# Heads 2 to 7: low queries meet a block of high keys, forget sums and cleared rows, and the matmul with the selector goes

## The chip, the cores and the metric

The kernel runs on all 8 cores of one Trainium2 chip. Every core runs the same program on its own rows: 128 of the 1024 prompt positions and 10 of the 64 sample positions, with no traffic between cores. The metric is the device time in microseconds of the slowest core.

## What is computed

One layer of a hybrid trunk. The part that matters here is the attention with forgetting: a head's score is the scaled product of query and key, plus a running sum of log forget values of the query's position less that of the key's position, masked causally, then softmax and the product with the values.

```python
def fox_attention(q, k, v, c_q, c_k, q_pos, k_pos):
    s = jnp.einsum('bqhd,bkhd->bhqk', q, k, preferred_element_type=jnp.float32) * ATTN_SCALE
    decay = jnp.transpose(c_q, (0, 2, 1))[..., :, None] - jnp.transpose(c_k, (0, 2, 1))[..., None, :]
    s = jnp.where(k_pos[None, :] <= q_pos[:, None], s + decay, NEG)
    p = jax.nn.softmax(s, axis=-1)
    return jnp.einsum('bhqk,bkhd->bqhd', p.astype(v.dtype), v)

def mixer_layer(...):
    proj = rmsnorm(x, norm_g) @ w_in
    q, k, v, g_a, f_pre, cb, cc, ch, g_c = jnp.split(proj, SPLIT_POINTS, axis=-1)
    ...
    logf = jax.nn.log_sigmoid((f_pre + b_f).astype(jnp.float32))
    c = jnp.cumsum(logf, axis=1)
    ...
    mix = jnp.concatenate([rmsnorm(att, att_g) * jax.nn.silu(g_a),
                           rmsnorm(z, conv_g) * jax.nn.silu(g_c)], axis=-1)
    out = x + mix @ w_out
```

There are 8 heads of 64 dimensions, 1024 prompt positions, and 64 sample positions that also see 1024 cached ones. The term of the query's own position is the same along a row of scores, so softmax does not need it: only minus the key's sum is added.

## The kernel before

Products are made in float32r, a form in which a float32 value is split into a high and a low part. Queries and keys are held that way. `kt[:, i, :]` is the key block of head `i`, 128 rows by 1024 positions: for an even head rows 0 to 63 are the high part and rows 64 to 127 the low part, for an odd head the halves are swapped (`HALVES` gives the pair of halves). `qp_hi[:, i, :]` has the high part of the query in both halves, `qp_lo[:, i, :]` has the low part in the half where the high keys are, and zeros in the other. So `qp_hi` against `kt` gives high times high plus high times low, and `qp_lo` against `kt` gives low times high.

The negated forget sums of the keys stand in `neg_ct`, 16 rows for the 8 heads (high and low parts), the other 112 rows cleared by GpSimd (line 769). A third matmul with the selector `sel[:, i, :]`, which is one in the rows of head `i`, adds them to the scores. So in `score(i)` (lines 1287 to 1308) each half of 512 positions takes three matmuls, lines 1303, 1304 and 1305, and the second half a short one with the causal mask (line 1307). `score(i)` waits for `exp_made`, since the scores go to a pair of PSUM banks that an earlier head must have left.

The program has one stream for each engine, written by hand, and semaphores between them. The first 155 us are projections. Then TensorE (PE) goes, in this order: `turn_c` (sums transposed into `neg_ct`), the cached keys `ckt` (line 1268), `score_sample`, `score(0)`, `score(1)`, `turn_sample`, `weigh_sample(0)` with the cached values `cv` (line 1337), `turn_p(0)` (line 1319), and for head `i` from 2 to 7: `score(i)`, at `i` = 2 `weigh_sample(1)`, at `i` = 3 the transpose of the sample's output `o_s` (line 1415), from 3 on a `weigh` (line 1356), from 4 on an `out_z` (line 1371), and `turn_p(i - 1)`. After the heads come the rest of the weighing and the output projection (line 1371 again).

VectorE (DVE) does for each head `top` (line 1027, the row maximum), `scale_p` (lines 1033 and 1034) and `p_first` (line 1042, half of the transposed weights from PSUM), and `put_att` and `put_z` between. ScalarE (ACT) does `soft` (line 689, exponential), `p_second` (line 698), and once `o_s` (line 724).

SyncE (SP) issues all loads and stores in one order. Near the attention stage that order is: `cv`, weight blocks 26 and 27, stores of keys and values, the residual rows into `y_out` (line 494), three small stores (lines 496, 498, 499), and then weight blocks 28 to 31 (line 434), which only the last projection reads. Each DMA raises a semaphore by 16 when it has landed.

Of the kernel before, what the change touches and what calls it, by code (L numbers as in the profile page):

```python
# [78 lines left out]
def build(nc, x_tiles, x_rows, x_own, w_kvf, w_blocks, small, squares, masks, cached_kt, cached_v,  # L79
          cached_lf, y_t, k_own, v_own, lf_own, k_new, v_new, lf_new, last_u):  # L80
    ctx = ExitStack()
    with ctx:
# [115 lines left out]
        cv = put("cv", [P, PB, AD], F32)  # L198
        sel = put("sel", [P, NH, P], F32R)
        neg_ct = put("neg_ct", [P, NB * P], F32R)  # L200
# [16 lines left out]
        assert spot[0] <= x_at + KD * 2 * P * 4  # L217
        put, spot = region(x_at + KD * 2 * P * 4)
        ckt = put("ckt", [P, CJ, PAST], F32)
        y_out = put("y_out", [P, NOUT, YC], F32)  # L220

# [17 lines left out]
        cache_lf_loaded = sem("cache_lf_loaded")  # L239
        residual_loaded = sem("residual_loaded")  # L240
        k_stored = sem("k_stored")
        v_stored = sem("v_stored")
# [53 lines left out]
        neg_c_made = sem("neg_c_made")  # L296
        sel_made = sem("sel_made")
        c_turned = sem("c_turned")
        c_cleared = sem("c_cleared")
        c_taken_act = sem("c_taken_act")  # L300
        c_taken_dve = sem("c_taken_dve")
# [83 lines left out]


        C_GROUPS = [(8, 12, 0, False), (12, 16, 1, True), (16, 17, 2, False), (0, 4, 0, True), (4, 8, 1, True)]
        S_BANK = 5
# [8 lines left out]
        def _(sp):  # L397
# [23 lines left out]
            def load_block(b):  # L421
                i = slot(b)
                if b >= SLOTS:
                    sp.wait_ge(*block_used(b - SLOTS))
                elif i < RAW:
                    sp.wait_ge(w_low_made, KD)
                elif i == RAW:
                    sp.wait_ge(w_low_made, RAW + 1)
                elif i == RAW + 1:
                    sp.wait_ge(w_low_made, RAW + 1)  # L430
                    sp.wait_ge(x_low_made, 2)
                elif i > RAW + 1:
                    sp.wait_ge(own_normed, 1)
                sp.dma_start(block(b), w_blocks[b]).then_inc(block_loaded[i], 16)

            sp.dma_start(small_f[:, :], small).then_inc(small_loaded, 16)
# [50 lines left out]
            load_block(NOWN + 2)  # L487

            sp.wait_ge(k_gained, 2)
# [9 lines left out]
            sp.dma_start(lf_new, lf[0:NS, NEW, :]).then_inc(lf_stored, 16)  # L499
            for b in range(NOWN + 4, NOWN + NOUT):  # L500
                load_block(b)
            for j in range(0, NOUT, 2):
                sp.wait_ge(y_made, min(j + 2, NOUT - 1))
                if j + 2 == NOUT:
                    sp.wait_ge(y_last_made, 1)
                sp.dma_start(y_t[:, j:j + 2, :], y_out[:, j:j + 2, :]).then_inc(y_stored, 16)
# [232 lines left out]
        def _(pool):  # L739
# [28 lines left out]
            pool.wait_ge(chunk_made, 3 * NT)  # L768
            pool.memset(neg_ct[:, :].bitcast(F32), 0.0).then_inc(c_cleared, 1)
            fold(a_sq, a_folded, a_squared)  # L770
            for n in range(NOUT - 1):
# [6 lines left out]
        def _(dve):  # L778
# [153 lines left out]
            for p in range(2, LAST):  # L932
# [8 lines left out]
                else:  # L941
                    x_low(p + 1)
                    if p == 6:
                        dve.wait_ge(q_high_made, 1)
                        dve.wait_ge(pads_made, 7)
                        for odd, (r, _) in enumerate(HALVES):
                            ins = dve.tensor_tensor(qp_lo[r, odd:NH:2, :], q_f[r, :, 0:P], qp_hi[r, odd:NH:2, :].bitcast(F32),
                                                    ALU.subtract)
                        ins.then_inc(q_ready, 1)
# [55 lines left out]
            for half in range(2):  # L1005
                first_of = sel_s[:, half * QS:P:QUAD].bitcast(F32)
                ins = dve.tensor_copy(sel[:, half:NH:2, :], first_of.unsqueeze(2).to_broadcast([P, CJ, P]))
            ins.then_inc(sel_made, 1)
# [113 lines left out]
        def _(pe):  # L1122
# [142 lines left out]
            for half in (1, 0):  # L1265
                pe.wait_ge(cache_k_loaded[half], 16)
                for j in range(CJ):
                    pe.matmul(ps[j * QUAD:(j + 1) * QUAD, S_BANK + half, :], qs[:, j, :], ckt[:, j, half * 512:(half + 1) * 512],  # L1268
                              start=True, stop=True)
            for g in (3, 4):  # L1270
# [16 lines left out]
            def score(i):  # L1287
# [18 lines left out]

# [22 lines left out]
            def weigh_sample(part):  # L1329
# [4 lines left out]
                for b in range(CJ * part, CJ * part + CJ):  # L1334
                    for j in range(CJ):
                        rows_j = slice(j * QUAD, (j + 1) * QUAD)
                        pe.matmul(ps[rows_j, 2, 0:P], pt_s[:, b, rows_j], cv[:, b, j * P:(j + 1) * P], start=b == 0, stop=False)  # L1337
                if part:
# [203 lines left out]
```

## Time and profile before

| | us |
|---|---|
| median of 3 runs | 213.84 |
| lowest, highest | 213.18, 214.24 |
| the profiled execution, time | 214.3 |
| its span on the slowest core, core 0 | 212.5 |
| spans of the eight cores | 209.5 to 212.5 |
| PE busy | 202.8 (95%) |
| DVE busy | 115.3 (54%) |
| ACT busy | 89.2 (42%) |
| POOL (GpSimd) busy | 14.2 (7%) |

The span runs from the first to the last instruction of a core; 1.8 us of the profiled execution lie around it. Times in the views are microseconds from the span's start on core 0. PE's busy share is that of a pipelined engine whose ends are modelled, so the chain of work that ended last says more than the share. The granted TensorE clock of core 0 is 0.992 of full speed over the span, and full in the attention stage.

### The profile page before, as it was taken

Reading aid. Unit: us, or ns where it says so; the run is one execution under the profiler, and the core shown is the slowest. Engines: PE = TensorE matmul, PEld = TensorE weight load, DVE = VectorE, ACT = ScalarE, POOL = GpSimd, SP = SyncE. Lnnn points to the kernel's source line nnn. Section 1 sums busy time; section 2 is a strip of 40 time slices with the busy share of each in tenths; the row PEclk is TensorE's granted clock in tenths of the full one; section 3 lists DMA queues with packets and bytes.
Section 4 is the critical chain, followed back from the end, with each engine's and each line's share of the span. In section 5 each row is a group of like instructions: output and inputs, shape, how many; then the busy total and the mean of one; then the engine's idle time right before and its main releaser. Section 6 shows DMA issues by size and latency. Waiting matters only on the chain.

```text
span 212.5 us, 3851 instructions; the slowest of 8 cores (209.5 to 212.5 us)
## 1 busy us (share of the span) xinstructions
PE 202.8 (95%) x1551; PEld 193.0 (91%) x1551; DVE 115.3 (54%) x274; ACT 89.2 (42%) x168; POOL 14.2 (7%) x28
## 2 busy tenths in 40 slices
PE   8489999999999999999999999999998999999992
PEld 8489999999999999999999999999956787889991
DVE  0178649616436225695615720186946889674341
ACT  2275827465324333433434331931276363333400
POOL 3000700000000000000000002003000000001141
PEclk9969999999999999999999999999999999999999
DMA  5999795899995554254253232993989200300002
GB/s 89 261 355 320 230 312 184 247 268 324 305 305 214 201 149 147 56 190 160 90 201 99 99 103 52 265 359 113 290 318 279 118 5 0 98 4 0 3 26 82
DMA packets 12722, 36.75 MB, mean 173 GB/s; under 512 B 1696, under 2 KB 3872, under 8 KB 12576
## 3 DMA queue, kind: packets, MB, share of 16 engines
q1 hardware_dynamic: 12704, 36.51, 54.6%
q8 instruction: 12, 0.20, 0.4%
q14 instruction: 6, 0.05, 0.1%
HBM read 35.14 MB, written 1.37 MB: 172 GB/s over the span
## 4 chain that ended last, share of the span: by engine, by line
PE 91%; DMA 4%; DVE 2%; ACT 1%; SPq 0%; POOLq 0%; issue 0%
PE ps L1165 21%; PE ps L1124 15%; PE ps L1126 14%; PE ps L1125 14%; PE ps L1371 7%; DMA xr<-in_x_tiles 4%; PE ps L1356 4%; PE ps L1319 4%; PE ps L1303 2%; PE ps L1305 2%; PE ps L1304 2%; PE ps L1155 2%; PE ps L1253 1%; PE ps L1268 1%; DVE pt_s L1066 1%; PE ps L1337 0%
## 5 line engine op out<-in xcount | busy, mean ns | idle before, releaser
L1124 PE MATMUL ps<-w_hi,xh 128*128 128x320 f32 (+1 forms) x192 | 64.0, 334 | 3.5 <-DVE xh L796 3.0
L1125 PE MATMUL ps<-w_lo,xh 128*128 128x320 f32 (+1 forms) x192 | 61.9, 322 | 0.0
L1126 PE MATMUL ps<-w_hi,xh 128*128 128x320 f32 (+1 forms) x192 | 61.8, 322 | 0.0
L1124 PEld LDWEIGHTS ps<-w_hi,xh 128*128 128x128 f32 x192 | 36.6, 191 | 4.0 <-issue 3.1
L1125 PEld LDWEIGHTS ps<-w_lo,xh 128*128 128x128 f32 x192 | 36.7, 191 | 0.0
L1126 PEld LDWEIGHTS ps<-w_hi,xh 128*128 128x128 f32 x192 | 36.6, 190 | 0.0
L1165 PE MATMUL ps<-ho,ring 128*128 128x138 f32 (+1 forms) x240 | 30.4, 281 | 0.0
L1165 PEld LDWEIGHTS ps<-ho,ring 128*128 128x128 f32 x240 | 29.7, 189 | 0.0
L1165 PE MATMUL ps<-ho,w_raw 128*128 128x138 f32 (+1 forms) x144 | 18.5, 281 | 0.0
L1165 PEld LDWEIGHTS ps<-ho,w_raw 128*128 128x128 f32 x144 | 18.0, 189 | 0.0
L801 DVE SCALAR_TENSOR_TENSOR w_lo<-w_raw,small_f,w_hi 128x1032 fp32r<-128x1032 f32 (+2 forms) x9 | 11.2, 1250 | 12.0 <-ACT w_hi L529 12.0
L689 ACT ACTIVATE prob<-ps,neg_max 128x1024 f32<-128x1024 f32 x8 | 8.9, 1115 | 15.2 <-DVE neg_max L1027 15.2
L842 DVE TENSOR_TENSOR kt<-ps,kt 64x512 fp32r<-64x512 f32 x16 | 11.0, 689 | 6.9 <-ACT kt L586 6.7
L586 ACT CAST kt<-ps 64x512 fp32r<-64x512 f32 x16 | 9.3, 579 | 9.3 <-PE ps L1155 9.1
L529 ACT ACTIVATE w_hi<-w_raw,small_f 128x1032 fp32r<-128x1032 f32 (+2 forms) x9 | 9.6, 1062 | 8.3 <-DMA w_raw<-in_w_kvf 8.1
L575 ACT ACTIVATE v_sb<-ps,x_inv 128x384 f32<-128x384 f32 x8 | 4.6, 576 | 20.0 <-PE ps L1126 20.0
L791 DVE TENSOR_TENSOR xh<-xr,xh 128x1024 fp32r<-128x1024 f32 (+1 forms) x8 | 9.3, 1157 | 5.8 <-ACT xh L521 5.7
L1027 DVE TENSOR_REDUCE neg_max<-ps 128x1 f32<-128x1024 f32 x8 | 9.8, 1222 | 0.9 <-PE ps L1307 0.5
L521 ACT CAST xh<-xr 128x1024 fp32r<-128x1024 f32 (+1 forms) x8 | 7.9, 992 | 4.7 <-DMA xr<-in_x_tiles 4.7
L536 ACT ACTIVATE xt<-xt 128x1024 f32<-128x1024 f32 x8 | 8.4, 1046 | 2.4 <-DMA xt<-in_x_rows 2.4
L1319 PE MATMUL ps<-squares_f,prob 128*128 128x128 f32 x64 | 8.5, 275 | 0.4 <-DVE prob L1034 0.4
L1356 PE MATMUL ps<-pt,v_sb 128*64 128x128 f32 x128 | 8.5, 278 | 0.0
(181 smaller groups left out, 262.5 us busy)
## 6 DMA issues: line engine op xcount, KB each, us to landing
ring<-in_w_blocks SPq DMA_DIRECT2D x20, 512.0 KB, 6.2
w_raw<-in_w_blocks SPq DMA_DIRECT2D x12, 512.0 KB, 6.1
w_raw<-in_w_kvf SPq DMA_DIRECT2D x8, 516.0 KB, 10.1
xt<-in_x_rows SPq DMA_DIRECT2D x8, 512.0 KB, 4.5
xr<-in_x_tiles SPq DMA_DIRECT2D x6, 512.0 KB, 6.0
ckt<-in_cached_kt SPq DMA_DIRECT2D x2, 1024.0 KB, 10.4
cv<-in_cached_v SPq DMA_DIRECT2D x1, 2048.0 KB, 11.8
xr<-in_x_tiles SPq DMA_DIRECT2D x2, 384.0 KB, 9.7
```

What stands on the lines that cost most here:

```text
L529: act.activation(w_hi[:, k, c0:c1], w_raws[k % RAWS][:, c0:c1], ACT.Copy, scale=gx[:, k:k + 1]).then_inc(w_high_made if c1 == KVF else w_f ...
L586: ins = act.copy(kt[r, odd:NH:2, t * P:(t + 1) * P], bank[r])
L801: dve.scalar_tensor_tensor(out=w_lo[:, k, c0:c1], in0=w_raws[k % RAWS][:, c0:c1], scalar=gx[:, k:k + 1], in1=w_hi[:, k, c0:c1].bitcast(F32 ...
L842: ins = dve.tensor_tensor(kt[other, odd:NH:2, cols], bank[r], kt[r, odd:NH:2, cols].bitcast(F32), ALU.subtract)
L1027: dve.tensor_reduce(neg_max[:, i:i + 1], ps[:, s:s + 2, :].rearrange("p b n -> p (b n)"), AX, ALU.max, negate=True).then_inc(max_made, 1)
L1124: pe.matmul(out, a_hi, b_hi_, start=first, stop=False)
L1125: pe.matmul(out, a_hi, b_lo_, start=False, stop=False)
L1126: return pe.matmul(out, a_lo, b_hi_, start=False, stop=last)
L1165: m = pe.matmul(out, w[:, k, :], ho[:, k, cols], start=k == 0, stop=k == KD - 1)
L1319: m = pe.transpose(ps[:, 5 + g, n * P:(n + 1) * P], prob[:, i % 2, b * P:(b + 1) * P], ident)
L1356: m = pe.matmul(ps[r, 7, cols], v_sb[:, b, p * P + n * HD:p * P + (n + 1) * HD], pt[:, p % 2, b, n, :], start=b == 0, stop=b == PB - 1)
L1371: m = pe.matmul(ps[:, bank, 0:YC], w[:, n % 2, k, :], src[:, k, :], start=k == 0, stop=k == CJ - 1)
```

## The change

For heads 2 to 7 a second key block `kd(i)` is made: in the half of the high keys a copy of them, in the other half the 16 rows of forget sums and below them cleared rows. The half of `qp_lo` that held zeros gets the selector of the head in its place (in the rows of the sums one or zero, elsewhere zero). Then `qp_lo` against `kd(i)` gives low times high and the forget sums in one matmul, and the matmul with `sel` is left out. Heads 0 and 1 go on as before, and `sel` shrinks to these two.

`kd_a` (heads 2 to 5) lies where `ckt` was, `kd_b` (heads 6 and 7) where `cv` was. GpSimd clears one half of each once PE is done with `ckt` or `cv` (the new semaphores `cache_scored`, `cache_weighed`), one head after the other. SP then copies, two DMAs from SBUF to SBUF for each head (64 rows of 4 KB and 16 rows of 4 KB): heads 2 to 5 ahead of weight blocks 28 to 30, heads 6 and 7 ahead of block 31. PE waits for `kd_loaded` of the pair before `score(i)`.

```diff
-        sel = put("sel", [P, NH, P], F32R)
+        sel = put("sel", [P, 2, P], F32R)
...
+        kd_a = region(ckt_at, spot[0])[0]("kd_a", [P, 4, SEQ], F32R)
+        kd_b = region(first, first + PB * AD * 4)[0]("kd_b", [P, 2, SEQ], F32R)
...
+            def load_kd(p):
+
+                for odd, (r, other) in enumerate(HALVES):
+                    i = 2 * p + odd
+                    sp.wait_ge(kd_cleared, i - 1)
+                    sp.dma_start(kd(i)[r, :].bitcast(F32), kt[r, i, :].bitcast(F32)).then_inc(kd_loaded[p - 1], 16)
+                    sp.dma_start(kd(i)[other.start:other.start + 2 * NH, :].bitcast(F32), neg_ct[0:2 * NH, 0:SEQ].bitcast(F32)).then_inc(kd_loaded[p - 1], 16)
...
-            for b in range(NOWN + 4, NOWN + NOUT):
+            sp.wait_ge(cache_scored, 2)
+            sp.wait_ge(kt_low_made, PB)
+            sp.wait_ge(*c_taken(3))
+            sp.wait_ge(*c_taken(4))
+            load_kd(1)
+            load_kd(2)
+            for b in range(NOWN + 4, NOWN + NOUT - 1):
                 load_block(b)
+            sp.wait_ge(cache_weighed, 2)
+            load_kd(3)
+            load_block(NOWN + NOUT - 1)
...
             pool.memset(neg_ct[:, :].bitcast(F32), 0.0).then_inc(c_cleared, 1)
+            for i in range(2, NH):
+                pool.wait_ge(*((cache_scored, 2) if i < 6 else (cache_weighed, 2)))
+                pool.wait_ge(*((kd_cleared, i - 2) if i > 2 else (c_cleared, 1)))
+                pool.memset(kd(i)[HALVES[i % 2][1], :].bitcast(F32), 0.0).then_inc(kd_cleared, 1)
+            pool.wait_ge(kd_cleared, NH - 2)
...
+                        for odd, (_, other) in enumerate(HALVES):
+                            first_of = sel_s[0:HD, QUAD + odd * QS:P:QUAD].bitcast(F32)
+                            ins = dve.tensor_copy(qp_lo[other, 2 + odd:NH:2, :], first_of.unsqueeze(2).to_broadcast([HD, CJ - 1, P]))
                         ins.then_inc(q_ready, 1)
...
-                first_of = sel_s[:, half * QS:P:QUAD].bitcast(F32)
-                ins = dve.tensor_copy(sel[:, half:NH:2, :], first_of.unsqueeze(2).to_broadcast([P, CJ, P]))
+                first_of = sel_s[:, half * QS:half * QS + 1].bitcast(F32)
+                ins = dve.tensor_copy(sel[:, half, :], first_of.to_broadcast([P, P]))
...
                     pe.wait_ge(exp_made, i)
+                    pe.wait_ge(kd_loaded[i // 2 - 1], 64)
...
                     pe.matmul(out, qp_hi[:, i, :], kt[:, i, cols], start=True, stop=False)
-                    pe.matmul(out, qp_lo[:, i, :], kt[:, i, cols], start=False, stop=False)
-                    m = pe.matmul(out, sel[:, i, :], neg_ct[:, cols], start=False, stop=half == 0)
+                    if i < 2:
+                        pe.matmul(out, qp_lo[:, i, :], kt[:, i, cols], start=False, stop=False)
+                        pe.matmul(out, sel[:, i, :], neg_ct[:, cols], start=False, stop=half == 0)
+                    else:
+                        pe.matmul(out, qp_lo[:, i, :], kd(i)[:, cols], start=False, stop=half == 0)
```

On PE, at `score(2)` and what stands around it (`turn_p(0)` ahead, `weigh_sample(1)` behind), the program before has:

```order
L1319 MATMUL ps<-squares_f,prob 128x128 x8
L1303 MATMUL ps<-kt,qp_hi 128x512
L1304 MATMUL ps<-kt,qp_lo 128x512
L1305 MATMUL ps<-neg_ct,sel 128x512
L1303 MATMUL ps<-kt,qp_hi 128x512
L1304 MATMUL ps<-kt,qp_lo 128x512
L1305 MATMUL ps<-neg_ct,sel 128x512
L1307 MATMUL ps<-future_b,ident_b 128x128
L1337 MATMUL ps<-cv,pt_s 32x128 x16
```

At the same place of PE the changed program has:

```order
L1358 MATMUL ps<-squares_f,prob 128x128 x8
L1339 MATMUL ps<-kt,qp_hi 128x512
L1344 MATMUL ps<-kd_a,qp_lo 128x512
L1339 MATMUL ps<-kt,qp_hi 128x512
L1344 MATMUL ps<-kd_a,qp_lo 128x512
L1346 MATMUL ps<-future_b,ident_b 128x128
L1376 MATMUL ps<-cv,pt_s 32x128 x16
```

Two long matmuls of six are gone, here and at each of the heads 3 to 7, and nothing else on PE has moved.

On SP, from the residual rows to the store of the result, the program before has:

```order
L494 DMA y_out<-in_x_own 128x8x138
L496 DMA out_last_u<-u_last 128x16
L498 DMA out_lf_own<-lf 128x8
L499 DMA out_lf_new<-lf 64x8
L434 DMA ring<-in_w_blocks 128x1024 x4
```

From the last small store on, the changed program has on SP:

```order
L517 DMA out_lf_new<-lf 64x8
L452 DMA kd_a<-kt 64x1024
L453 DMA kd_a<-neg_ct 16x1024
...
L445 DMA ring<-in_w_blocks 128x1024 x3
L452 DMA kd_b<-kt 64x1024
L453 DMA kd_b<-neg_ct 16x1024
L452 DMA kd_b<-kt 64x1024
L453 DMA kd_b<-neg_ct 16x1024
L445 DMA ring<-in_w_blocks 128x1024
```

Eight copies for heads 2 to 5 (the pair of rows four times) now stand ahead of the three weight blocks, and four ahead of the last one.

On POOL, behind the clearing of `neg_ct`, the changed program has:

```order
L796 MEMSET neg_ct 128x2176
L800 MEMSET kd_a 64x1024 x4
L800 MEMSET kd_b 64x1024 x2
L791 TENSOR_TENSOR a_sq<-a_sq 128x138 x3
```

The six clearings are new; before, the sums of squares of the attention's output (`a_sq`) followed `neg_ct` at once.

## Rows read from the trace of the kernel before

**Rows 1.** The page: the chain that ended last, shares by engine.

```profile
PE 91%; DMA 4%; DVE 2%; ACT 1%; SPq 0%; POOLq 0%; issue 0%
```

**Rows 2.** The chain that ended last, from 155 us: start, us, what.

```profile
155.87 1.85 PE ps L1268 x16
...
167.17 0.24 PE ps L1303
...
167.64 0.23 PE ps L1305
...
168.64 1.01 PE ps L1337 x32
...
170.00 1.02 PE ps L1319 x8
...
172.49 0.12 PE ps L1415
...
180.63 1.02 PE ps L1356 x16
```

**Rows 3.** Timeline of DVE, 158 to 184 us: start, us, instruction, idle before.

```profile
158.30 1.28 DVE L1017 CAST neg_ct<-ps 16x512 fp32r<-16x512 f32 x2 [1.82 <-PE ps L1253]
...
168.63 0.75 DVE L1034 TENSOR_SCALAR prob<-prob,rden 128x1024 f32<-128x1024 f32 x1
169.30 1.22 DVE L1027 TENSOR_REDUCE neg_max<-ps 128x1 f32<-128x1024 f32 x1
...
171.79 0.17 DVE L1033 RECIPROCAL rden<-den 128x1 f32<-128x1 f32 x1 [0.47 <-ACT prob L689]
...
178.76 0.69 DVE L1042 COPY pt<-ps 128x512 f32<-128x512 f32 x1
...
183.26 0.69 DVE L1042 COPY pt<-ps 128x512 f32<-128x512 f32 x1 [1.38 <-PE ps L1319]
```

**Rows 4.** Timeline of ACT, 170 to 172 us.

```profile
170.55 1.12 ACT L689 ACTIVATE prob<-ps,neg_max 128x1024 f32<-128x1024 f32 x1 [1.68 <-DVE neg_max L1027]
...
171.66 0.36 ACT L724 ACTIVATE o_s<-ps,rden 128x128 f32<-128x128 f32 x1
```

**Rows 5.** Timeline of SP's DMA issues, 149 to 162 us.

```profile
149.36 1.07 SPq L494 DMA_DIRECT2D y_out<-in_x_own  x1
150.49 6.53 SPq L496 DMA_DIRECT2D out_last_u<-u_last  x1
...
158.12 1.82 SPq L434 DMA_DIRECT2D ring<-in_w_blocks  x3
```

**Rows 6.** DMA issues by line: count, KB each, us from issue to landing.

```profile
y_out<-in_x_own SPq DMA_DIRECT2D x1, 552.0 KB, 14.4
...
out_k_own<-k_sq SPq DMA_DIRECT2D x1, 256.0 KB, 10.6
...
out_lf_new<-lf SPq DMA_DIRECT2D x1, 2.0 KB, 6.7
```

**Rows 7.** The same view for 182 to 184 us, weight block 31 alone.

```profile
ring<-in_w_blocks SPq DMA_DIRECT2D x1, 512.0 KB, 3.6
```

**Rows 8.** Busy time in a window; the last columns are PEclk, DMA share, GB/s.

```profile
164.00:165.00 1.00, 0.38 (x16) 0.38 (x20) 1.00 (x2) 0.24 (x1) 0.00 (x0) 1.00 1.02 401
```

**Rows 9.** Timeline of POOL: the clearing of `neg_ct`.

```profile
144.65 1.92 POOL L769 MEMSET neg_ct<- 128x2176 f32 x1 [14.70 <-PE ps L1126]
```

**Rows 10.** Timeline of DVE where the split of queries and the selector are made.

```profile
116.82 0.43 DVE L859 TENSOR_TENSOR u_sb<-ps,c_sb 128x130 f32<-128x130 f32 x3 [0.59 <-PE ps L1165]
...
121.14 0.69 DVE L813 TENSOR_REDUCE k_ss<-k_sq 128x8 f32<-128x512 f32 x1 [1.00 <-ACT k_sq L557]
...
144.99 0.69 DVE L813 TENSOR_REDUCE k_ss<-k_sq 128x8 f32<-128x512 f32 x1 [1.06 <-ACT k_sq L557]
...
153.13 0.76 DVE L1007 CAST sel<-sel_s 128x512 fp32r<-128x512 f32 x2
...
154.93 0.30 DVE L853 COPY ga<-ps 128x138 f32<-128x138 f32 x1 [0.70 <-PE ps L1165]
```

More of the change, by code:

```diff
@@ L218, in build @@
         put, spot = region(x_at + KD * 2 * P * 4)
+        ckt_at = spot[0]
         ckt = put("ckt", [P, CJ, PAST], F32)
+        kd_a = region(ckt_at, spot[0])[0]("kd_a", [P, 4, SEQ], F32R)
+        kd_b = region(first, first + PB * AD * 4)[0]("kd_b", [P, 2, SEQ], F32R)
         y_out = put("y_out", [P, NOUT, YC], F32)
@@ L240, in build @@
         residual_loaded = sem("residual_loaded")
+        kd_loaded = [sem(f"kd_loaded_{i}") for i in range(1, NH // 2)]
         k_stored = sem("k_stored")
@@ L297, in build @@
         sel_made = sem("sel_made")
+        cache_scored = sem("cache_scored")
+        cache_weighed = sem("cache_weighed")
         c_turned = sem("c_turned")
         c_cleared = sem("c_cleared")
+        kd_cleared = sem("kd_cleared")
         c_taken_act = sem("c_taken_act")
@@ L384, in x_raw, with kd @@
             return (xr1 if p == 1 else xr0)[:, :].rearrange("p (k n) -> p k n", n=P)
+        def kd(i):
+            return kd_a[:, i - 2, :] if i < 6 else kd_b[:, i - 6, :]
         C_GROUPS = [(8, 12, 0, False), (12, 16, 1, True), (16, 17, 2, False), (0, 4, 0, True), (4, 8, 1, True)]
@@ L946, in _ @@
                         for odd, (r, _) in enumerate(HALVES):
-                            ins = dve.tensor_tensor(qp_lo[r, odd:NH:2, :], q_f[r, :, 0:P], qp_hi[r, odd:NH:2, :].bitcast(F32),
-                                                    ALU.subtract)
+                            dve.tensor_tensor(qp_lo[r, odd:NH:2, :], q_f[r, :, 0:P], qp_hi[r, odd:NH:2, :].bitcast(F32), ALU.subtract)
+                        for odd, (_, other) in enumerate(HALVES):
+                            first_of = sel_s[0:HD, QUAD + odd * QS:P:QUAD].bitcast(F32)
+                            ins = dve.tensor_copy(qp_lo[other, 2 + odd:NH:2, :], first_of.unsqueeze(2).to_broadcast([HD, CJ - 1, P]))
                         ins.then_inc(q_ready, 1)
@@ L1267, in _ @@
                 for j in range(CJ):
-                    pe.matmul(ps[j * QUAD:(j + 1) * QUAD, S_BANK + half, :], qs[:, j, :], ckt[:, j, half * 512:(half + 1) * 512],
-                              start=True, stop=True)
+                    m = pe.matmul(ps[j * QUAD:(j + 1) * QUAD, S_BANK + half, :], qs[:, j, :], ckt[:, j, half * 512:(half + 1) * 512],
+                                  start=True, stop=True)
+                m.then_inc(cache_scored, 1)
             for g in (3, 4):
@@ L1336, in weigh_sample @@
                         rows_j = slice(j * QUAD, (j + 1) * QUAD)
-                        pe.matmul(ps[rows_j, 2, 0:P], pt_s[:, b, rows_j], cv[:, b, j * P:(j + 1) * P], start=b == 0, stop=False)
+                        m = pe.matmul(ps[rows_j, 2, 0:P], pt_s[:, b, rows_j], cv[:, b, j * P:(j + 1) * P], start=b == 0, stop=False)
+                m.then_inc(cache_weighed, 1)
                 if part:
```

## The prediction

> **What bounds the kernel now.** I read the page's chain first: 91% of it is PE [rows 1], so a matmul that goes takes its time with it, unless PE then waits for something. Next I read the chain in order of time over the heads [rows 2]: from `score(2)` at 167.17 us to the last projection it goes through PE without a gap, `score`, weighing, `out_z` and `turn_p` in turn. So the question is not whether PE is the bound, but how early the work that PE meets next is ready. That is read from the timelines of DVE and ACT [rows 3, 4]: how close behind PE do they run? And the changed program adds one thing that PE waits for, a landing, so the queue of DMAs comes last [rows 5 to 8].
>
> **What the change takes away.** A matmul with the selector stands 0.23 us on the chain [rows 2]. Two for each of six heads go: 12 times 0.233 is 2.80 us. `score(i)` then takes 1.00 us in place of 1.47. The matmul against `kd` has the shape of the one against `kt` and costs the same. Now I walk down PE with the times of the trace less what has been gained, and look at each step for what it waits for.
>
> `score(2)` starts at 167.17 as now and ends at 168.17, 0.47 earlier. `turn_p(1)`, now at 170.00, comes to 169.53; it needs `scale_p(1)`, which ends at 168.63 + 0.75 = 169.38 [rows 2, 3]. It just fits. `score(3)` ends 0.93 earlier, at 171.56. Behind it stands the transpose of `o_s`, now at 172.49, and `o_s` is ready at 171.66 + 0.36 = 172.02 [rows 2, 4]. Does that come earlier too? No: ACT makes `o_s` behind `soft(2)`, which started at 170.55, when `top(2)` was done, and `top(2)` started at 169.30 right behind `scale_p(1)` on DVE, not when the scores were there [rows 3, 4]. So PE waits about 0.5 us, and the gain falls from 0.93 to 0.44 (172.49 less 172.05).
>
> `score(4)` and `score(5)` bring it to 1.37. Then comes the first half of the weighing of heads 2 and 3, now at 180.63 [rows 2], which needs `p_first(3)`. DVE ends that at 178.76 + 0.69 = 179.45, and between 171.79 and 183.26 no row of DVE carries an idle time: it is full from `scale_p(2)` on, so this moment stays where it is [rows 3]. PE goes on at about 179.48, and the gain there can be 1.15 at most, whatever was gained ahead of it. `score(6)` and `score(7)` add 0.93. Behind them I find no third place: DVE waits for PE again at 183.26, by 1.38 us [rows 3], and the tail to 208.78 is fed by PE [rows 2]. **The sum is 1.15 + 0.93 = 2.08 us**, out of 2.80.
>
> **What it adds, and where it hides.** The copies. SP now waits for the sums of the first 1024 positions, which DVE finishes at 158.30 + 1.28 = 159.58 [rows 3], and then issues two DMAs for each head. Three block loads took 1.82 us to issue [rows 5], 0.6 us each, so the four copies of heads 2 and 3 are issued from 159.6 on, the last of them near 161.2. They are 2 times 320 KB, 0.66 MB. In front of them in the queue are the residual rows, landing at 149.36 + 14.4 = 163.8, and the last small store, issued just ahead of the blocks at 158.12 and landing 6.7 us on, at 164.3 or some tenths later [rows 5, 6]. With 401 GB/s as in the window behind that [rows 8], 0.66 MB take 1.6 us: landing near 165.9. `score(2)` wants them at 167.17, so 1.3 us are to spare on core 0; on this end the wait costs nothing. The other end is the nearest row of a copy out of SBUF, the store of keys: 256 KB, 10.6 us from issue to landing, behind 2 MB of cached values [rows 6]. With that the copies land at 161.2 + 10.6 = 171.8, 4.6 us late. The row of block 31 says 3.6 us for 512 KB with an empty queue [rows 7], so most of the 10.6 is queue; I take the early end, since the queue in front is known. A landing up to 0.72 us late (167.9) costs nothing either: the wait for `p_first(3)` swallows it.
>
> Rows do not show a copy from SBUF to SBUF over 64 rows. The Trainium skill (SBUF — State Buffer, Door 1: The DMA port swizzle) says that rows 0 to 63 reach only half of the memory's DMA ports, so that such a transfer runs at about half rate. By that the 0.66 MB would take 3.3 us and land at 167.5, 0.3 us late, and the sum would still be 2.08; it speaks against this change and moves the copies toward the rival below.
>
> The clearings. One of 2176 elements took 1.92 us on POOL [rows 9], on 128 rows; for 1024 elements on 64 rows I take 0.9. From 155.87 + 1.85 = 157.7, when PE is done with `ckt` [rows 2], four of them end at 161.3; the second, for head 3, ends at 159.5, ahead of the sums that SP waits for. Those of heads 6 and 7 start when the second part of the sample's weighing is done, at 168.64 + 1.01 less 0.47, near 169.2 [rows 2], and end near 171.0. Behind them on POOL stands the first fold of `a_sq`, which needs the output of heads 0 and 1 and the next pair, far later, so nobody waits. Does a clearing hold DVE up? During that of `neg_ct`, a reduction of DVE took 0.69 us, as it did at 121.14 without one [rows 9, 10]: between nothing and 0.9 us each, I take nothing.
>
> The rest lies beside PE. Two copies into `qp_lo` (384 elements on 64 rows; the two of `sel`, 512 elements, took 0.76 us together [rows 10]) cost DVE 0.6 to 0.76 us at 116.2, where it idled for 0.59 us and again for 1.00 before 121.14 [rows 10]: at most 0.2 us is passed on and ends there. The smaller `sel` gives back about 0.4 us at 153.13, ahead of a wait of 0.70 us for PE [rows 10]: nothing. Blocks 28 to 30 are issued some 4 us later, and only the last projection reads them; block 31 still waits for its slot until 182 us [rows 7]. SP's wait for the last reader of `cv` ends near 169.2; the copies of heads 6 and 7, issued behind the clearing at 171.0, land some 4 us later by the row of block 31, and `score(6)` stands behind the weighing at 179.48. I set all of these at nothing; their cover is 4 us and more.
>
> **The rivals.** *Copies late.* One mechanism, the queue in front of `score(2)`: SP's issue can stand still while the queue is full, as it did for 6.53 us at 150.49 [rows 5], or the copies run slowly. A wait of x us over 0.72 leaves 2.80 less x. Landing 168.9 to 171.0 us is a result within the noise, and beyond 171.0 the kernel is **slower**: with 171.8, as the store of keys has it, 1.8 us slower, **215.6 us**. For it: no cover but 1.3 us on the slowest core. Against: blocks 28 to 30, in the same place of the queue, were issued at 0.6 us each, without a stand [rows 5].
>
> *DVE held.* If a clearing on POOL lies over `scale_p(2)`, which follows the row at 171.79, the full stretch of DVE moves by up to 0.9 us [rows 3, 9], the point at 179.45 with it, and the gain is 1.18: **212.7 us**. For it: `scale_p` reads and writes SBUF, and no such instruction ran during the clearing of `neg_ct`. Against: the last clearing should be done at 171.0, 0.8 us and more earlier.
>
> The Trainium skill (SBUF — State Buffer, Who interferes with whom) makes this a rule: a DVE instruction of that kind in its two-port mode and any GpSimd instruction exclude each other for their whole length. By it the clearing at 169.25 would also start 0.1 us late, behind `scale_p(1)`, and the sum keeps its 2.08 as long as the last one ends ahead of 171.9.
>
> *The whole gain.* If `o_s` and `p_first(3)` are ready earlier than I read, 2.80 us: **211.0**. *No gain.* If DVE and ACT, not PE, set the pace of all six heads, 0.5 us or less: **213.3**. Against it: DVE waits 1.38 us for PE at 183.26, and 0.47 for ACT at 171.79 [rows 3].
>
> **How the numbers follow.** The profiled execution has 214.3 us, 0.5 over the median of the runs, 213.84. By its own time the forecast is 214.3 less 2.08, 212.2; against the median it is 213.84 less 2.08, **211.8 us**. Chances: the forecast (with landings up to 168.9 in it) 0.55; copies late but within the noise 0.12; late and slower 0.10; DVE held 0.10, half of it over the bound; the whole gain 0.08; no gain 0.05. The bound for a difference that a measurement can tell is 0.5%, 1.07 us. So faster 0.55 + 0.08 + 0.05 = 0.68, same 0.12 + 0.05 + 0.05 = 0.22, slower 0.10. The range goes from the whole gain, with 0.1 us for the runs' scatter, to 213.6, which takes in DVE held, no gain, and the part of the late copies up to a landing near 170: 210.9 to 213.6, with some 0.85 in it.
>
> **What would show it.** In the profile after: no matmul with `sel` beyond heads 0 and 1, `score(2)` of about 1.0 us; PE idle before it only if the copies are late, and then put down to a DMA into `kd_a`; PE idle for about 0.5 us before the transpose of `o_s`, put down to ACT, and a short one before the weighing of heads 2 and 3, put down to DVE's copy into `pt`; `scale_p` at 0.75 us still; DVE's `k_ss` and the stage before 155 us unmoved. The prediction is wrong if PE waits for `kd_a` by more than 0.7 us, if the DVE rows between 171 and 180 us lengthen, or if the two waits are not there.

## The result, and the profile after

| | before | after |
|---|---|---|
| median, us | 213.89 | 210.55 |
| lowest and highest of 4 runs | 213.18, 214.24 | 210.37, 211.41 |
| ratio, 95% interval | | 0.9856 [0.9819, 0.9893] |
| the profiled execution, time | 214.3 | 210.67 |
| its span, slowest core | 212.5 (core 0) | 208.7 (core 3) |
| stage of the heads: first `turn_c` row of PE to start of DVE's last row | 54.06 | 51.99 |
| end: start of DVE's last row to the end of the span | 3.7 | 2.7 |

The kernel is faster by 3.34 us; the forecast was a gain of 2.08 and 211.8 us, and the range ended at 210.9. A second batch, with six runs of the changed kernel, gave 211.20 us against 213.70, 0.9899 [0.9870, 0.9928]. By the two intervals the gain is 2.3 to 3.9 us in the first batch and 1.5 to 2.8 us in the second, and the forecast lies in the second alone. So the total does not say how far the forecast was off; the parts of the span do.

I cut the span in three. The stage of the heads begins where PE first transposes forget sums, and ends where DVE begins its last addition. These are the rows at the two cuts, from the timelines of PE and of DVE, with SP's issue of the last store; first the kernel before, core 0:

```profile
154.72 0.49 PE L1253 MATMUL ps<-squares_f,neg_c 128*16 128x128 f32 x3
...
208.78 0.30 DVE L1116 TENSOR_TENSOR y_out<-y_out,y_sum 128x138 f32<-128x138 f32 x1
...
209.16 0.33 SPq L506 DMA_DIRECT2D out_y_t<-y_out  x1
```

and the changed kernel, core 3:

```profile
154.03 0.71 PE L1287 MATMUL ps<-squares_f,neg_c 128*16 128x128 f32 x5
...
206.02 0.30 DVE L1150 TENSOR_TENSOR y_out<-y_out,y_sum 128x138 f32<-128x138 f32 x1
```

The stage goes from 208.78 - 154.72 = 54.06 us to 206.02 - 154.03 = 51.99: **2.07 us less, the sum that was forecast** (though not by the steps that were forecast, as shown below), and on every other core it is the same within 0.02. The end goes from 212.5 - 208.78 = 3.7 to 208.7 - 206.02 = 2.7, **1.0 us less, which the forecast has nowhere**; on the eight cores it is 0.6 to 1.1 us less. The remaining 0.7 is the start: the slowest core happened to reach the stage at 154.03 in place of 154.72. Over the eight cores the start lies between 151.5 and 154.7 in both kernels, with means 152.9 and 152.7, so that part is scatter.

**The stage.** The chain of the page, which answers to [rows 1], and PE's timeline around heads 2 and 3, which answers to [rows 2] (start, us, what, idle before):

```profile
PE 89%; DVE 3%; DMA 3%; issue 1%; ACT 1%; SPq 0%; POOLq 0%; ACTq 0%
```

```profile
165.37 1.09 PE L1358 MATMUL ps<-squares_f,prob 128*128 128x128 f32 x8 [0.37 <-DVE prob L1068]
166.22 0.48 PE L1339 MATMUL ps<-kt,qp_hi 128*128 128x512 f32 x1
166.53 0.40 PE L1344 MATMUL ps<-kd_a,qp_lo 128*128 128x512 f32 x1
...
169.60 0.47 PE L1339 MATMUL ps<-kt,qp_hi 128*128 128x512 f32 x1
...
171.36 0.33 PE L1455 MATMUL ps<-squares_f,o_s 128*128 128x128 f32 x1 [0.51 <-ACT o_s L751]
171.62 1.09 PE L1396 MATMUL ps<-pt,v_sb 128*64 128x128 f32 x16
...
178.55 0.23 PE L1346 MATMUL ps<-future_b,ident_b 128*128 128x128 bf16 x1
178.71 1.09 PE L1396 MATMUL ps<-pt,v_sb 128*64 128x128 f32 x16
```

`score(2)` at 166.22 has no idle time: the copies are there. The transpose of `o_s` waits 0.51 us for ACT. At 178.71, where heads 2 and 3 are first weighed, no idle time stands, though the forecast put its second wait there. ACT and DVE, which answer to [rows 4] and [rows 3]:

```profile
169.84 1.12 ACT L716 ACTIVATE prob<-ps,neg_max 128x1024 f32<-128x1024 f32 x1 [1.68 <-DVE neg_max L1061]
...
170.95 0.36 ACT L751 ACTIVATE o_s<-ps,rden 128x128 f32<-128x128 f32 x1
```

```profile
167.92 0.75 DVE L1068 TENSOR_SCALAR prob<-prob,rden 128x1024 f32<-128x1024 f32 x1
168.59 1.22 DVE L1061 TENSOR_REDUCE neg_max<-ps 128x1 f32<-128x1024 f32 x1
...
171.28 0.75 DVE L1068 TENSOR_SCALAR prob<-prob,rden 128x1024 f32<-128x1024 f32 x1
...
177.92 0.68 DVE L1076 COPY pt<-ps 128x512 f32<-128x512 f32 x1
...
181.42 0.69 DVE L1076 COPY pt<-ps 128x512 f32<-128x512 f32 x1 [0.62 <-PE ps L1358]
```

`p_first(3)` ends at 178.60, and PE wants it at 178.71: it fits by 0.1 us.

**What was added.** SP's issues (compare [rows 5]), the landings (compare [rows 6]) and GpSimd:

```profile
159.44 0.51 SPq L452 DMA_DIRECT2D kd_a<-kt  x1
160.00 1.49 SPq L453 DMA_DIRECT2D kd_a<-neg_ct  x1
161.55 0.57 SPq L452 DMA_DIRECT2D kd_a<-kt  x1
162.16 0.58 SPq L453 DMA_DIRECT2D kd_a<-neg_ct  x1
```

```profile
kd_a<-kt SPq DMA_DIRECT2D x4, 256.0 KB, 3.4
...
kd_a<-neg_ct SPq DMA_DIRECT2D x4, 64.0 KB, 3.3
```

```profile
157.12 4.14 POOL L800 MEMSET kd_a<- 64x1024 f32 x4 [11.25 <-PE ps L1302]
168.56 2.07 POOL L800 MEMSET kd_b<- 64x1024 f32 x2 [7.30 <-PE ps L1376]
```

The last copy of heads 2 and 3 is issued at 162.16 and lands 3.3 us later, near 165.5, 0.7 us ahead of `score(2)`. The view of busy time says how fast the copies run; the last columns are PEclk, DMA share and GB/s:

```profile
162.00:163.00 1.00, 1.00 (x11) 0.95 (x10) 0.06 (x1) 0.98 (x1) 0.00 (x0) 1.00 0.72 139
163.00:164.00 1.00, 0.33 (x7) 0.09 (x8) 0.83 (x2) 0.49 (x3) 0.00 (x0) 1.00 0.97 197
```

With the DMA engines full (share 0.97) they move 197 GB/s, where [rows 8] have 401 at a share of 1.02. The Trainium skill (SBUF — State Buffer, Door 1: The DMA port swizzle) has half rate for a transfer on rows 0 to 63, and this trace agrees with it. The two rates also differ in that the loads of [rows 8] read the chip's main memory and the copies read SBUF; no run here separates the two. The landing that half rate gave, 167.5, was still too late by 1.3 us (165.5 here is 166.2 on the clock of the kernel before, whose stage begins 0.7 later). The queue in front had emptied earlier than forecast: its last small store, issued at 156.72, landed 5.3 us on, at 162.0, which is 162.7 on that clock, in place of 164.3.

**The end.** Here SP's waits from 195 us to the end, total, times and longest in us: first before, then after.

```profile
SPq L511 <- DMA out_y_t<-y_out: 2.4, 1, 2.4
```

```profile
SPq L538 <- DMA out_y_t<-y_out: 1.4, 1, 1.4
```

Nothing in the code of that wait is changed. What differs is one small transfer on another queue. In the view of DMAs, before, from 210.4 to 210.9 us:

```profile
q14 instruction: 1, 0.01, 3.9%
```

and after, from 205.7 to 206.3 us:

```profile
q14 instruction: 1, 0.01, 4.5%
```

This is a load of 8 KB of instructions. Before, it starts 1.5 to 1.6 us after DVE's last row has ended (209.08 on core 0), when the last store is about to land. After, it starts 0.1 to 0.4 us before that row ends (206.32 on core 3), and on core 3 it is over at 206.4, before the first packet of the last store. By the records of single packets the store's data are through 1.5 to 1.6 us after DVE's last row before, and 1.5 us after (1.7 on cores 6 and 7, where the load lasted 1.4 to 1.5 us and SP waits 1.7). What is late before is the write that raises the semaphore: of the sixteen packets of 4 bytes that close the store, fifteen are through at 1.5 us, and the sixteenth starts where the load ends, at 1.8 to 2.1 us, on all eight cores. That is a correlation so far. The experiments below move the load.

### The profile page after: what moved, and what is told of

Same layout as the page of the kernel before. It is cut to its first block, busy times and chain, and to the rows that moved or that the text cites. A ratio compares the mean times of both kernels' runs of the same rounds, so it can differ in the third digit from the quotient of the medians.

```text
span 208.7 us, 3863 instructions; the slowest of 8 cores (206.3 to 208.7 us)
## 1 busy us (share of the span) xinstructions
PE 200.5 (96%) x1539; PEld 191.1 (92%) x1539; DVE 115.0 (55%) x276; ACT 89.3 (43%) x168; POOL 19.0 (9%) x34
## 3 DMA queue, kind: packets, MB, share of 16 engines
HBM read 35.14 MB, written 1.37 MB: 175 GB/s over the span
## 4 chain that ended last, share of the span: by engine, by line
PE 89%; DVE 3%; DMA 3%; issue 1%; ACT 1%; SPq 0%; POOLq 0%; ACTq 0%
PE ps L1199 22%; PE ps L1158 15%; PE ps L1160 15%; PE ps L1159 15%; PE ps L1411 7%; PE ps L1396 4%; DMA xr<-in_x_tiles 3%; PE ps L1358 3%; PE ps L1189 2%; PE ps L1339 1%; DVE neg_max L1061 1%; PE ps L1287 1%; PE ps L1344 1%; PE ps L1302 1%; DVE prob L1068 1%
## 5 line engine op out<-in xcount | busy, mean ns | idle before, releaser
L791 POOL TENSOR_TENSOR z_sq<-z_sq 128x138 f32<-128x138 f32 x3 | 1.3, 446 | 102.8 <-ACT z_sq L682 102.5
```

## Experiments

Ratios are to the kernel before, run beside them. "Stage" and "end" are cut as above; the expectations count the end from the end of DVE's last row, 0.3 us less.

**1. Only the length of DVE's program.** The changed kernel has two DVE instructions more than the kernel before. Here the kernel before gets two small ones that do nothing of use.

```diff
                         ins.then_inc(q_ready, 1)
+                        for n in range(2):
+                            dve.memset(spare[:, n:n + 1], 0.0)
```

> The kernel before, with two tiny clearings more on DVE beside the split of the queries, as many DVE instructions as the change adds. In the profile after, the stage from the first transpose of the sums to the last DVE row takes 2.07 us less on every core, and the last store waits 1.4 us in place of 2.4 for its landing. Theory 'code': the last 1.0 us has nothing to do with attention; in the kernel before a load of instructions falls on the last store, and the longer program moves it. If DVE's length is what moves it, this run has the stage of before (54.06 us), the wait for the last store at 1.4, and is 1.0 us faster: about 212.9. Rival 'queue': the copies change how the DMA queue stands at the end; then this run equals the kernel before, 213.9, with 2.4 us of wait. If the code that matters is that of SP or GpSimd, the same.

Measured: 213.54 us, 0.9944 [0.9909, 0.9979]. The stage keeps its 54.1 us on all cores. The load now comes 0.2 to 0.3 us before DVE's last row ends, and on six cores the end is 2.6 to 2.9 us in place of 3.7, with the wait (1.6 us on core 0)

```profile
SPq L512 <- DMA out_y_t<-y_out: 1.4, 1, 1.4
```

On cores 4 and 5 the end is still 3.6 and 3.8: there the load itself took 2.0 to 2.2 us and lay over the store's own packets. Two instructions that do nothing make the kernel faster by 0.6%, about 1.2 us, with the stage unchanged.

**2. Only the copies.** The kernel before with the clearings, the copies and their waits of the changed kernel, but with all three matmuls as before and no selector in `qp_lo`.

```diff
+            load_kd(1)
+            load_kd(2)
+            for b in range(NOWN + 4, NOWN + NOUT - 1):
...
+                    pe.wait_ge(kd_loaded[i // 2 - 1], 64)
```

> The changed kernel with all clearings, copies and waits, but TensorE takes the three matmuls of before for every head, sel is made for all heads, and qp_lo keeps its zeros: what the copies cost without what they bring, and DVE's length as before. My terms put all of the copies at nothing: stage 54.06 us as before. If the 1.0 us at the end comes with the code of DVE alone, the wait for the last store is 2.4 us and the time 213.9; if it comes with the copies or with the code of SP and GpSimd, it is 1.4 us and the time 212.9. If the copies cost something in the stage, it is over 54.1.

Measured: 215.01 us, 1.0009 [0.9974, 1.0044]; stage 54.07, end 3.6 to 3.8 on all cores, the load where it was, and

```profile
SPq L538 <- DMA out_y_t<-y_out: 2.4, 1, 2.4
```

The copies and clearings cost nothing, as forecast, and the short end comes neither from SP's and GpSimd's longer programs nor from the other order of transfers.

**3. Only the matmuls.** The kernel before without the matmul with `sel` for heads 2 to 7, so the forget sums are missing from these heads' scores.

```diff
-                    pe.matmul(out, qp_lo[:, i, :], kt[:, i, cols], start=False, stop=False)
-                    m = pe.matmul(out, sel[:, i, :], neg_ct[:, cols], start=False, stop=half == 0)
+                    pe.matmul(out, qp_lo[:, i, :], kt[:, i, cols], start=False, stop=half == 0 and i >= 2)
+                    if i < 2:
+                        pe.matmul(out, sel[:, i, :], neg_ct[:, cols], start=False, stop=half == 0)
```

> The kernel before, with the selector's matmul left out for heads 2 to 7 and nothing in its place, so the forget sums are missing from these heads' scores. What the dropped matmuls bring without any copy. By my terms the stage is 51.99 us, as in the changed kernel (2.80 gained, the rest waited away at the transpose of o_s), the end of the kernel as before, 211.8 us in all. If the copies hide a cost, it is below 51.9. If the shorter code of TensorE moves the load at the end, the wait for the last store is 1.4 us.

Measured: 212.29 us, 0.9897 [0.9866, 0.9928]; stage 51.96 to 51.98 on all cores, the changed kernel's; end 3.6 to 3.8. PE has the same wait:

```profile
171.62 0.33 PE L1416 MATMUL ps<-squares_f,o_s 128*128 128x128 f32 x1 [0.51 <-ACT o_s L724]
```

So the dropped matmuls alone give the 2.07 us of the stage, and nothing of the end. The product of 1 and 3 is 0.9944 x 0.9897 = 0.984, within the interval of the first measurement.

**4. The load put back.** In the changed kernel GpSimd, in place of DVE, writes the selector into `qp_lo`. DVE's program is then as long as before; all else is changed.

```diff
-                            ins = dve.tensor_copy(qp_lo[other, 2 + odd:NH:2, :], first_of.unsqueeze(2).to_broadcast([HD, CJ - 1, P]))
+                pool.wait_ge(*((sel_put, 1) if odd else (c_cleared, 1)))
+                pool.tensor_copy(qp_lo[other, 2 + odd:NH:2, :], first_of.unsqueeze(2).to_broadcast([HD, CJ - 1, P])).then_inc(sel_put, 1)
...
+                    pe.wait_ge(sel_put, 2)
```

> The changed kernel, with the two copies of the selector into the low queries made by GpSimd (behind its clearing of the forget sums, near 146.6 us) in place of VectorE (near 116.2 us). VectorE's program is then as long as in the kernel before, all else is the changed kernel's. Theory (1.0 us of the gain comes from VectorE's program being two instructions longer, which moves the last load of instructions ahead of the last store): the stage stays at 51.99 us (first sums turned to last row of VectorE), but the last store is waited for by 2.3 to 2.4 us again in place of 1.4, the end is 3.2 to 3.4 us long on most cores, and the time is about 1.0 us over that of the changed kernel run beside it: a ratio near 0.990 to the kernel before. Rival (the shorter end belongs to the changed stage itself, to the shorter streams of TensorE or SyncE, or to other timing): the wait stays at 1.4 us and the ratio at 0.9856.

> The changed kernel as it is, beside the run with the selector put by GpSimd. Theory: the last store is waited for by 1.4 us, stage 51.99 us, ratio to the kernel before 0.9856 as in the first result, and about 1.0 us (0.5%) below the other run. Rival: both runs agree within 0.2%.

Measured side by side: 212.46 us, 0.9936 [0.9914, 0.9959], with the copies on GpSimd, and 211.20, 0.9899 [0.9870, 0.9928], for the changed kernel again. The stage is 52.0 us on all cores of both. The load is back at 1.5 to 1.6 us after DVE's last row, and SP waits, with GpSimd's copies and with DVE's:

```profile
SPq L539 <- DMA out_y_t<-y_out: 2.4, 1, 2.4
```

```profile
SPq L538 <- DMA out_y_t<-y_out: 1.5, 1, 1.5
```

The end is 3.9 to 4.05 us with the copies on GpSimd, 0.3 longer than before: there the last barrier waits 0.5 us for PE's sequencer in place of 0.2, which I did not follow up. With 1 and 2 this shows where the end's 1.0 us comes from: the length of DVE's program places a load of instructions, and the load, at the wrong moment, delays the last store. On all 32 cores of the kernel before and of experiments 2, 3 and 4 (copies on GpSimd) the load starts 1.5 to 1.6 us behind DVE's last row, and SP waits 2.3 to 2.6 us. In the second run of the changed kernel the load took 1.6 to 1.8 us on cores 2, 3, 6 and 7, and the wait there was 1.8 to 2.0 us. So the gain at the end is 0.4 to 1.1 us by core over both runs of the changed kernel, and its time scatters with it. Experiment 8 shows that the load is not all of this scatter.

**5. The wait for `o_s`.** In the changed kernel the transpose goes behind the first half of the weighing of heads 0 and 1.

```diff
-                elif i == 3:
-                    pe.wait_ge(o_taken, 1)
-                    pe.transpose(ps[:, 2, P:2 * P], o_s[:, :], ident).then_inc(o_turned, 1)
                 if i >= 3:
                     weigh((i - 3) // 2, (i - 3) % 2)
+                if i == 3:
+                    pe.wait_ge(o_taken, 1)
+                    pe.transpose(ps[:, 2, P:2 * P], o_s[:, :], ident).then_inc(o_turned, 1)
```

> The changed kernel, with the transpose of o_s behind the first half of the weighing of heads 0 and 1 in place of ahead of it. In the profile after, PE idles 0.51 us before it and the transpose itself takes 0.33 us on the chain in place of 0.12, and there is no wait for DVE at the weighing of heads 2 and 3. Theory 'one wait': the o_s wait is all of the difference between 2.80 and 2.07 us, 0.72: without it the stage is 51.3 us if DVE then keeps up. My prediction's second wait, for p_first(3) on DVE, comes in place of it: then PE idles up to 0.7 us before the weighing of heads 2 and 3, and the stage stays near 51.8 to 52.0.

Measured: 211.70 us, 0.9852 [0.9796, 0.9907]; stage 51.96, a mere 0.03 less. PE's wait for `o_s` is gone and the one that the forecast named stands in its place:

```profile
172.88 0.33 PE L1457 MATMUL ps<-squares_f,o_s 128*128 128x128 f32 x1
...
179.73 1.09 PE L1396 MATMUL ps<-pt,v_sb 128*64 128x128 f32 x16 [0.23 <-DVE pt L1076]
```

In experiment 7, where both waits are gone, the matmuls from 171.70 to 175.19 stand as here, and this weighing starts at 179.23, 0.50 us earlier. The chain that ended last goes through DVE from 172.16 to 179.69 here. DVE's full stretch is a real second limit, just under the first.

**6. The stretch of DVE.** DVE's gating of `z` (four rows, 1.18 us together, at 173.51) goes to idle times ahead of `pt_s`.

```diff
             top_sample()
+            gate_z(0, 1)
             top(0)
...
+            gate_z(1, CJ).then_inc(z_gated, 1)
```

> The changed kernel, with DVE's four products that gate z (1.18 us in a row at 173.5 in the profile after) moved to DVE's idle times ahead of the sample's transposed weights: one behind the sample's maximum, three behind the reciprocal of its sum. The transpose of o_s stays where it is. If the wait for o_s alone keeps TensorE from the whole 2.80 us, this changes nothing: stage 51.99 us (from the first transpose of the sums to the start of the last DVE row), with 0.5 us idle before that transpose. If DVE's full stretch were already a bound by itself, the stage falls below 51.9.

Measured, one run: 212.94 us, with stage 52.0 on all cores, since PE's wait for `o_s` is all there:

```profile
173.64 0.33 PE L1459 MATMUL ps<-squares_f,o_s 128*128 128x128 f32 x1 [0.50 <-ACT o_s L751]
```

**7. Both.** Edits 5 and 6 together: the transpose behind the weighing, and the gating of `z` early.

```diff
+            gate_z(1, CJ).then_inc(z_gated, 1)
...
+                if i == 3:
+                    pe.wait_ge(o_taken, 1)
```

> Both: the gating of z moved as in e5, and the transpose of o_s behind the weighing as in e4. Theory 'two bounds side by side': each alone gives nothing, both give the rest of the 2.80 us, so the stage is 51.99 less 0.73, 51.3 us, with no idle time of TensorE from the first turn_p of the heads on, and the time falls by 0.7 us against the changed kernel at the same end of the kernel. Rival: a third wait takes their place, and the stage stays above 51.7.

Measured: 211.48 us, 0.9858 [0.9825, 0.9891]; stage 51.40 to 51.43 on all cores, 0.56 less than the changed kernel, and PE has no idle time behind 168 us in the heads. Each edit alone gives next to nothing, both give 2.63 of the gross 2.80. Of the missing 0.17, 0.16 is the transpose's new place: from the mask matmul of `score(3)` to `turn_p(2)` PE takes 1.47 us (171.70 to 173.17), 1.31 before.

**8. Both, with the load moved further.** As 7, with eight small DVE instructions as in 1.

```diff
+                        for n in range(8):
+                            dve.memset(spare[:, n:n + 1], 0.0)
```

> e6 with eight tiny clearings more on DVE beside the split of the queries, so that the load of instructions that fell 0.3 us ahead of the last DVE row in the changed kernel is asked for some steps earlier. If the end of the kernel hangs on where that load falls, the wait for the last store is 1.4 us on every core, where e4 had 1.4 to 2.4 from core to core, and the time is that of e6 or up to 0.5 us less. If the wait still differs from core to core, the load is not what decides it.

Measured: 210.61 us, 0.9833 [0.9793, 0.9874], the lowest ratio of all; stage 51.44. The load now starts 2.2 to 2.5 us before DVE's last row ends and is over at least 1.7 us before it, and the store's packets are through 1.4 to 1.5 us behind that row on every core. Yet the wait is not 1.4 us on every core, as expected: it is 1.3 to 1.4 us on cores 0, 1, 5 and 6, and 1.6 to 2.0 us on cores 2, 3, 4 and 7, and the end is 2.6 to 3.2 us. So a landing can be some 0.6 us late with no load of instructions beside it. The load decides the 1.0 us of experiments 1 and 4; what causes this smaller scatter stays open. The interval of the time overlaps with the changed kernel's.

**9. Copies late.** In the changed kernel, blocks 28 to 30 go ahead of the copies of heads 2 to 5.

```diff
-            load_kd(1)
-            load_kd(2)
             for b in range(NOWN + 4, NOWN + NOUT - 1):
                 load_block(b)
+            load_kd(1)
+            load_kd(2)
```

> The changed kernel with the eight copies for heads 2 to 5 issued behind weight blocks 28 to 30 in place of ahead of them. In the profile after, the copies of heads 2 and 3 were all issued by 162.2 us and landed 3.3 us later, 0.7 us ahead of score(2) on core 3. With three issues of 0.6 us and 1.57 MB (3.9 us at 401 GB/s) in front they land some 3 to 4 us late. By the rival's law of my prediction, 2.80 less the wait: a wait of 3.3 us gives a loss of 0.5 us, stage 54.6, time 1.5 us under to 0.5 us over the kernel before as its end falls. If the stage stays at 52.0, the place in the queue does not matter.

Measured: 219.60 us, 1.0227 [1.0178, 1.0277], slower, and by more than expected. On core 4, the slowest, PE's row of `score(2)`, and then the busy times of the wait and of what follows (PEclk, DMA share and GB/s are the last three):

```profile
174.67 0.76 PE L1339 MATMUL ps<-kt,qp_hi 128*128 128x512 f32 x1 [6.29 <-DMA kd_a<-neg_ct]
```

```profile
168.30:174.60 6.30, 0.08 (x1) 0.00 (x0) 1.58 (x4) 1.68 (x3) 0.00 (x0) 0.83 0.93 161
174.60:178.00 3.40, 3.33 (x29) 2.46 (x33) 1.12 (x1) 0.00 (x0) 0.00 (x0) 0.50 0.02 10
178.00:181.00 3.00, 3.00 (x36) 1.94 (x28) 1.16 (x4) 2.16 (x4) 1.90 (x2) 0.80 0.07 15
```

The wait is 6.29 us, and the prediction's rule would make the stage 6.29 - 2.80 = 3.5 longer. It is 59.84 - 54.05 = 5.8. The rest is in the column of the granted clock: after 6.3 us in which PE did nearly nothing it has 0.50, the lower level of 1.2 GHz, for 3.4 us, and 0.80 on the mean for 3.0 more. That costs 0.50 x 3.4 + 0.20 x 3.0 = 2.3 us, and 3.5 + 2.3 = 5.8. Core 5, with a wait of 3.66 and a clock of 0.52 over the 3.4 us behind it, comes out by the same sum: 3.66 - 2.80 + 0.48 x 3.4 = 2.5, measured 2.7. Over the eight cores the waits are 3.7 to 7.0 us, the stage loses 1.8 to 3.0 us beyond the rule, and the records of the granted clock account for that within some 0.1 us on each core.

**10. DVE held.** In the changed kernel each of the two late clearings is made three times, so that GpSimd is busy over `scale_p(2)`.

```diff
+                for n in range(2 if i >= 6 else 0):
+                    pool.memset(kd(i)[HALVES[i % 2][1], :].bitcast(F32), 0.0).then_inc(kd_again, 1)
+                    pool.wait_ge(kd_again, 2 * (i - 6) + n + 1)
                 pool.memset(kd(i)[HALVES[i % 2][1], :].bitcast(F32), 0.0).then_inc(kd_cleared, 1)
```

> The changed kernel, with each of GpSimd's two clearings behind the sample's weighing (heads 6 and 7) made three times, one after the other: six clearings of about 1.03 us in place of two, so that GpSimd is busy from about 168.6 to 174.8 us and lies over DVE's scaling of head 2's weights (0.75 us, near 171.3 us) and over the row maximum of head 3. Theory (a clearing does not hold DVE up): the scaling keeps its 0.75 us, the row maximum its 1.22 us, the stage its 51.99 us (first sums turned to last row of DVE), and the time stays that of the changed kernel, 0.9856 of the kernel before within 0.4%. Rival (DVE held, or GpSimd held by DVE, for the whole length of the other): the scaling starts or ends up to 1.03 us later, so the point at which DVE hands over head 3's weights moves by as much, PE waits there for up to 1.0 us, and the time is up to 1.0 us (0.5%) longer; or a clearing lengthens by DVE's 0.75 us and the time stays.

Measured: 211.72 us, 0.9889 [0.9839, 0.9939]; stage 52.00 to 52.03. GpSimd's rows and DVE's at the same time:

```profile
171.27 0.95 POOL L804 MEMSET kd_b<- 64x1024 f32 x1
172.34 2.32 POOL L802 MEMSET kd_b<- 64x1024 f32 x2
```

```profile
171.73 0.16 DVE L1071 RECIPROCAL rden<-den 128x1 f32<-128x1 f32 x1 [0.67 <-ACT prob L717]
171.93 0.84 DVE L1072 TENSOR_SCALAR prob<-prob,rden 128x1024 f32<-128x1024 f32 x1
172.69 1.20 DVE L1065 TENSOR_REDUCE neg_max<-ps 128x1 f32<-128x1024 f32 x1
```

`scale_p(2)` starts while a clearing runs, right behind the reciprocal and 0.29 us before that clearing ends, and takes 0.84 us in place of 0.75. The second row of POOL joins two clearings: taken singly, the first of them, which starts 0.43 us before the scaling ends, takes 1.32 us where a clearing takes 0.95, and the second 0.94. It is so on all eight cores. The Trainium skill (SBUF — State Buffer, Who interferes with whom) says of a DVE instruction in its two-port mode and one of GpSimd that the one that issues first keeps the shared ports for its whole length and that the other is blocked. For GpSimd as the second of the two the trace nearly agrees with it: 0.37 us longer, with 0.43 us of the scaling left. For DVE as the second it does not: 0.09 us longer in place of 0.29, and the measurement decides. Some 0.04 us of it reaches the stage.

The end shows the load of instructions once more. The changed kernel has a further load some 4 us behind DVE's last row, when the core is done; with GpSimd's longer program it comes 0.5 to 0.7 us behind that row. The wait for the last store is then 1.4 to 2.7 us by core, longest on core 6, where that load lasted 1.64 us. So it is not DVE's program alone whose length counts.

## Why the prediction missed, step by step

**The tail: this is the step that failed.** The prediction's walk down PE ends with "the tail to 208.78 is fed by PE", and the sum takes what follows 208.78 as it was. But that stretch went from 3.7 to 2.7 us. The sum lacks a term of up to 1.0 us for the load of instructions; with it the forecast is 211.8 - 1.0 = 210.8, and the two measurements, 210.55 and 211.20, lie about that. Experiments 1 and 4 show the term from both sides (by core it is 0.4 to 1.1 us), and by 2 and 3 neither the copies nor the dropped matmuls make it. Could it have been read? The trace of before has the wait of 2.4 us at the end and a load in the middle of it; that two instructions more would move the load off the store could not be worked out from it, only that the end was open by some 1.0 us to the better.

**Twelve matmuls at 0.233.** Right: from head 4 on the heads follow each other by 0.46 us less each, and experiment 3 gives the whole stage by the matmuls alone.

**The wait for `o_s`.** Right in place, too small in size. Forecast: 0.49 us. Measured: 0.51 us idle, and 0.21 around it. Ahead of a wait the mask's matmul runs out alone, 0.23 us, where before the transpose followed it after 0.07, and behind the wait the transpose takes 0.26 until the next matmul starts, where it took 0.21. From the mask's matmul to the weighing, 170.62 to 171.62, it is 1.00 in place of 0.28: 0.72 in all, and 2.80 - 0.72 = 2.08.

**The wait for `p_first(3)`.** Not there in the changed kernel. The prediction held that moment at 179.45 because DVE's rows carry no idle time from 171.79 on. It was to cut a gain of 1.37 to 1.15 there. After the larger loss at `o_s` only 1.15 was left (4 x 0.467 - 0.72), and the moment itself came 0.16 earlier than forecast (178.60 is 179.29 on the clock of the kernel before), so DVE was in time by 0.1 us. So two errors offset each other: 2.80 - 0.72 had been forecast as 2.80 - 0.49 - 0.22. That the stage came out at the 2.07 us of the forecast is luck in this part, and by the prediction's own sign, that it is wrong if the two waits are not there, this step failed. Experiment 5 shows that the limit is real, experiments 5 to 7 that the two waits stand one behind the other.

**What it adds costs nothing.** Right (experiment 2), with less cover than forecast: 0.7 us in place of 1.3, since one issue took 1.49 us and the copies run at half rate.

**The rivals.** *Copies late* is real and has the right sign, and its point of decision is the place in the queue, as argued; but a late copy costs more than its wait, by the clock (experiment 9). *DVE held* falls (experiment 10): an overlap costs the scaling 0.09 us, not 0.9. *The whole gain* named 211.0, near to the time, for a reason that was not the one: the two waits were not both absent. *No gain* falls with the stage.

## What to carry to other kernels

When a change adds or drops instructions, look at the last microseconds of the trace for loads of instructions that meet the last store: up to 1.0 us was won here by two DVE instructions, whatever they did, and it was lost again when they went to another engine. Compare stages between two rows that both kernels have, not whole spans, so that such a gain is not booked to the edit. Behind a matmul that goes, list each operand that PE then meets in turn, and price a wait by what PE loses until the next matmul, not by the idle time alone.

## What the runs showed that was not expected

- A load of 8 KB of instructions, 0.3 to 2.2 us long, delays the end of a store that it meets by some 1.0 us (waits of 2.3 to 2.6 us in place of 1.4). The Trainium skill (Runtime: NRT & Kernel Launch, Instruction fetch mechanics) calls the cost of fetching the next block mostly hidden; at the last store it is not. The sixteenth of the packets that close the store goes out where the load ends; why the semaphore rises only 0.8 to 1.0 us after that in the kernel before, and 0.4 us after the last packet on most cores of the changed one, stays open.
- After an idle time of 6.3 us PE had a granted clock of 0.50 over the next 3.4 us and 0.80 over the 3.0 us behind them (core 4 of experiment 9), after 3.66 us 0.52 over 3.4 us (core 5). Waits of 0.5 us left it at 1.00.
- Copies from SBUF to SBUF on 64 rows moved 197 GB/s with the DMA engines 97% busy, and SP took 0.5 to 1.5 us to issue one.
